# Sums of weight blocks of the seven-product units formed inside the raw weight slot

### What does this kernel compute?

```python
def _swiglu_ffn(x, g_norm, w_gate_up, w_down):
    h = _rms_norm(x, g_norm)
    gate, up = jnp.split(h @ w_gate_up, 2, axis=-1)
    return (jax.nn.silu(gate) * up) @ w_down
...
    # second block
    u = causal_depthwise_conv(h @ ffn_w_up[l].astype(h.dtype), ffn_conv_w[l], ffn_conv_b[l])
    x = x + (jax.nn.silu(u[..., :D_FF]) * u[..., D_FF:]) @ ffn_w_down[l].astype(x.dtype)
```

### Which lines change?

The four sums are formed in place. One instruction over two blocks (with a reversed order of blocks) makes two of them, two more instructions make the others, all in the raw slot of the unit. ScalarE rounds the sums into `wsum_h`, which now lies in the memory of `xth` and `xtl`; VectorE writes the low half of the sums back into the same raw slot, and TensorE reads it there. So the copy of unit U+4 into the slot of a seven-product unit U is issued when TensorE has used U, no longer when VectorE has formed the sums. The issue loop of SyncE is written out, with this wait for the units concerned. The wait for the older unit's use moves from the sums (VectorE) to the rounding of the sums (ScalarE). The products five and seven swap the blocks that they read.

```diff
-        wsum_at = (o_sc + 2048 + SEVEN * 6 * P, o_xh)
-        wsum = [at(f"wsum{i}", [2048], o) for i, o in enumerate(wsum_at)]
-        wsum_l = [at(f"wsum_l{i}", [2048], o, F32R) for i, o in enumerate(wsum_at)]
-        wsum_h = [at(f"wsum_h{i}", [2048], o + 2048, F32R) for i, o in enumerate(wsum_at)]
+        raw_l = at("raw_l", [SLOTS, UNIT], o_raw, F32R)
+        wsum_h = [at(f"wsum_h{i}", [UNIT], o, F32R) for i, o in enumerate((o_xh, o_xl))]
...
         def w_sums(e, i):
-            return (wsum if e < 2 else fwsum)[i % 2], (wsum_h if e < 2 else fwsum_h)[i % 2], (wsum_l if e < 2 else fwsum_l)[i % 2]
+            s = (down_at(e) + sevens(e)[i]) % SLOTS
+            return raw[:, s, :], wsum_h[i % 2], raw_l[:, s, :]
...
-            groups = TOTAL // SLOTS - 1
-            with sp.Fori(0, groups) as t:
-                for j in range(SLOTS):
-
-                    sp.wait_ge(lo_ready, SLOTS * t + j + 1)
-                    sp.dma_start(raw[:, j, :], stream[SLOTS * t + (SLOTS + j)]).then_inc(raw_ready[j], 16)
-            for u in range(SLOTS * (groups + 1), TOTAL):
-                sp.wait_ge(lo_ready, u - SLOTS + 1)
+            for u in range(SLOTS, TOTAL):
+                if is_seven(u - SLOTS):
+                    sp.wait_ge(unit_used, u - SLOTS + 1)
+                else:
+                    sp.wait_ge(lo_ready, u - SLOTS + 1)
                 sp.dma_start(raw[:, u % SLOTS, :], stream[u]).then_inc(raw_ready[u % SLOTS], 16)
...
             def sums_hi(e, i):
                 f, h, _ = w_sums(e, i)
                 act.wait_ge(lo_ready, down_at(e) + sevens(e)[i] + 1)
-                act.activation(h[:, :], f[:, :], ACT.Copy).then_inc(side_hi, 1)
+                act.wait_ge(unit_used, down_at(e) + (sevens(e)[i - 2] + 1 if i >= 2 else 0))
+                act.activation(h[:, :], f, ACT.Copy).then_inc(side_hi, 1)
...
             def sums(e, i):
 
                 U = down_at(e) + sevens(e)[i]
-                s, n = U % SLOTS, made_count(e, 4 * len(sevens(e)) + 3 * i)
-                b12, b11, b22, b21 = (raw[:, s, 512 * b:512 * b + 512] for b in range(4))
-                t1, t3, t2, t4 = (w_sums(e, i)[0][:, 512 * b:512 * b + 512] for b in range(4))
-                if i >= 1:
-                    dve.wait_ge(unit_used, down_at(e) + (SEVEN_POS[i - 2] + 1 if i >= 2 else 0))
-                dve.tensor_tensor(t1, b12, b11, ALU.subtract).then_inc(side_made, 1)
-                dve.tensor_tensor(t3, b22, b12, ALU.subtract).then_inc(side_made, 1)
+                n = made_count(e, 4 * len(sevens(e)) + 3 * i)
+                blocks = raw[:, U % SLOTS, :].rearrange("p (b c) -> p b c", c=512)
+                t1, b22, b21 = blocks[:, 1, :], blocks[:, 2, :], blocks[:, 3, :]
                 dve.wait_ge(side_made, n + 1)
-                dve.tensor_tensor(t2, b22, t1, ALU.subtract).then_inc(side_made, 1)
+                dve.tensor_tensor(blocks[:, 1::-1, :], blocks[:, 0:4:2, :], blocks[:, 1::-1, :],
+                                  ALU.subtract).then_inc(side_made, 1)
+                dve.wait_ge(side_made, n + 2)
+                dve.tensor_tensor(b22, b22, t1, ALU.subtract).then_inc(side_made, 1)
                 dve.wait_ge(side_made, n + 3)
-                dve.tensor_tensor(t4, b21, t2, ALU.subtract).then_inc(lo_ready, 1)
+                dve.tensor_tensor(b21, b21, b22, ALU.subtract).then_inc(lo_ready, 1)
 
             def sums_lo(e, i):
                 f, h, w = w_sums(e, i)
                 dve.wait_ge(side_hi, w_hi_count(e, i + 1))
-                dve.tensor_tensor(w[:, :], f[:, :], h[:, :], ALU.subtract).then_inc(side_lo, 1)
+                dve.tensor_tensor(w, f, h[:, :], ALU.subtract).then_inc(side_lo, 1)
```

More of the change, by code:

```diff
@@ L180, in two_blocks_kernel @@
         fsum_h = at("fsum_h", [2 * 3 * P], o_sc + 2 * 3 * P, F32R)
[L181 to L184, removed]
         fusum = at("fusum", [3, 512], o_sc + 2048)
@@ L1140, in lo @@
                 if is_seven(U):
-                    dve.tensor_tensor(wlo[:, s, 512:UNIT], raw[:, s, 512:UNIT], whi[:, s, 512:UNIT], ALU.subtract)
+                    dve.tensor_tensor(wlo[:, s, 512:UNIT], raw[:, s, 512:UNIT], whi[:, s, 512:UNIT],
+                                  ALU.subtract).then_inc(side_made, 1)
                 else:
@@ L1917, in p5 @@
                 def p5():
-                    split3(b5, sum_h[:, s1], sum_l[:, s1], wh[:, w[0]], wl[:, w[0]], first, last)
+                    split3(b5, sum_h[:, s1], sum_l[:, s1], wh[:, w[1]], wl[:, w[1]], first, last)
                 def p7():
-                    return split3(b7, yth3[:, y, m1], ytl3[:, y, m1], wh[:, w[1]], wl[:, w[1]], first, last)
+                    return split3(b7, yth3[:, y, m1], ytl3[:, y, m1], wh[:, w[0]], wl[:, w[0]], first, last)
                 def p6():
```

### Where does the old version spend its time?

The page is one execution under the profiler, slowest core; times in us unless marked ns, Lnnn a source line. Parts: engine busy times, 40 slices in busy tenths (PEclk is TensorE's granted clock), DMA queues, the critical chain, the costliest instruction groups (busy, mean ns, idle before and its releaser), DMA issues.

```text
span 1214.1 us, 17930 instructions
## 1 busy us (share of the span) xinstructions
PE 1205.5 (99%) x7099; PEld 1048.0 (86%) x7099; DVE 903.9 (74%) x1105; ACT 671.1 (55%) x807; POOL 51.3 (4%) x101
## 2 busy tenths in 40 slices
PE   9999999999999999999999999999999999999998
PEld 7888888888899888888888889999888888999986
DVE  5566465568886685566988986988887998698886
ACT  7655354445466664444648556555655755566553
POOL 2000000000010000000010020000001011000000
PEclk9999999999999999999999999999999999999999
DMA  9644645545654335554555454455574435555550
GB/s 349 232 164 168 223 147 200 194 163 196 243 191 166 131 141 206 207 179 168 193 214 174 139 177 161 152 205 174 174 262 161 140 107 184 191 179 180 196 196 35
DMA packets 32568, 220.40 MB, mean 182 GB/s; under 512 B 3888, under 2 KB 4048, under 8 KB 6768
## 3 DMA queue, kind: packets, MB, share of 16 engines
q1 hardware_dynamic: 29888, 212.33, 49.3%
q0 software_dynamic: 1664, 5.41, 1.3%
q10 hardware_dynamic: 944, 1.64, 0.4%
HBM read 218.31 MB, written 1.05 MB: 181 GB/s over the span
## 4 chain that ended last, share of the span: by engine, by line
PE 92%; DVE 6%; DMA 1%; issue 0%; POOL 0%; ACT 0%; ACTq 0%; POOLq 0%; DVEq 0%
PE acc L1850 20%; PE acc L1852 20%; PE acc L1851 20%; PE tb L1878 3%; PE tb L2521 3%; PE tb L2520 3%; PE acc L2520 3%; PE acc L2521 3%; PE tb L2518 3%; PE acc L2518 3%; DVE cacc L1534 3%; DVE wlo L1143 1%; PE acc L2158 1%; PE acc L2160 1%; PE acc L2161 1%; PE tb L1850 1%
## 5 line engine op out<-in xcount | busy, mean ns | idle before, releaser
L1143 DVE TENSOR_TENSOR wlo<-raw,whi 128x2048 fp32r<-128x2048 f32 x184 | 417.3, 2287 | 131.8 <-ACT whi L592 131.8
L592 ACT ACTIVATE whi<-raw 128x2048 fp32r<-128x2048 f32 (+1 forms) x198 | 368.4, 1882 | 56.5 <-PE acc L1852 43.9
L1850 PE MATMUL acc<-whi,xth 128*128 128x512 f32 x704 | 279.8, 397 | 0.6 <-DVE xtl L1241 0.5
L1852 PE MATMUL acc<-whi,xtl 128*128 128x512 f32 x704 | 274.7, 390 | 0.0
L1851 PE MATMUL acc<-wlo,xth 128*128 128x512 f32 x704 | 274.3, 390 | 0.0
L1850 PE MATMUL acc<-whi,yth 128*128 128x512 f32 (+1 forms) x428 | 169.0, 395 | 0.0
L1852 PE MATMUL acc<-whi,ytl 128*128 128x512 f32 (+1 forms) x428 | 166.6, 389 | 0.0
L1851 PE MATMUL acc<-wlo,yth 128*128 128x512 f32 (+1 forms) x428 | 166.4, 389 | 0.0
L1850 PEld LDWEIGHTS acc<-whi,xth 128*128 128x128 f32 x704 | 132.3, 188 | 28.0 <-DVE wlo L1232 1.3
L1852 PEld LDWEIGHTS acc<-whi,xtl 128*128 128x128 f32 x704 | 132.2, 188 | 28.1
L1851 PEld LDWEIGHTS acc<-wlo,xth 128*128 128x128 f32 x704 | 132.4, 188 | 25.7
(11 more groups left out here) (407 smaller groups left out, 1919.3 us busy)
## 6 DMA issues: line engine op xcount, KB each, us to landing
raw<-in_stream SPq DMA_DIRECT2D x200, 1024.0 KB, 5.0
rb<-in_rel_rows POOLq DMA_DIRECT2D x8, 256.0 KB, 2.9
x<-in_x_in ACTq DMA_DIRECT2D x4, 256.0 KB, 7.4
raw<-in_stream SPq DMA_DIRECT2D x2, 512.0 KB, 9.3
gs_sb<-in_gs_row POOLq DMA_DIRECT2D x1, 1024.0 KB, 7.6
frow<-in_fin_row POOLq DMA_DIRECT2D x2, 512.0 KB, 6.0
raw<-in_stream SPq DMA_DIRECT2D x2, 256.0 KB, 7.0
ws_sb<-in_ws_t POOLq DMA_DIRECT2D x1, 512.0 KB, 7.7
```

Source lines behind the costliest of these rows:

```text
L592: act.activation(whi[:, s, c0:UNIT], raw[:, s, c0:UNIT], ACT.Copy).then_inc(hi_ready, 1)
L1143: dve.tensor_tensor(wlo[:, s, :], raw[:, s, :], whi[:, s, :], ALU.subtract).then_inc(lo_ready, 1)
L1850: pe.matmul(o, xh, wh, start=first, stop=False)
L1852: return pe.matmul(o, xl, wh, start=False, stop=last)
```

### How fast was the old version?

| what | value |
|---|---|
| median of 3 runs | 1215.93 us (1215.68 to 1216.15) |
| span of the profiled execution | 1214.1 us |
| TensorE matmul busy | 1205.5 us (99%) |
| VectorE busy | 903.9 us (74%) |
| ScalarE busy | 671.1 us (55%) |
| DMA | 220.40 MB, mean 182 GB/s |
| TensorE's waits that the profile shows | three, all at the start of the kernel: 1.5, 0.7 and 0.5 us |

### Did it help?

| | before | after |
|---|---|---|
| median | 1215.81 us (1215.53 to 1216.15, 6 runs) | 1219.59 us (1219.07 to 1221.43, 6 runs) |
| span of the profiled execution | 1214.1 us | 1217.3 us |

The account below looks back on a forecast made before the run. TensorE was taken to bound the kernel where the change acts, so its new waits add in full: 2 x 1.8 + 2 = 5.6 us, less a few tenths for slack, gave 1221.2 us, between 1217.0 and 1225.5 us.

Parts of the forecast that it names:

- Fewer instructions on VectorE: Where the change acts: TensorE waits for nothing there, so nothing VectorE saves on sums can shorten the span.
- The late copy: Copy into a seven-product unit's slot starts after TensorE's use, takes 5.0 us; first down stage's fold ends near 328.2, not 323.8.
- the order of VectorE's program: End of first down stage: fold, then unit 11 until 330.4, unit 12 until 332.6 to 333.3 instead of 328.7, then first add.
- The third stage: Third down stage: unit 8 is the last seven-product unit, unit 12 waits for it with less time left; about 2 us.
- The first two stages: First two down stages: about 1.8 us lost in each, from the late first add and unit 7's late low half.
- The add of the first stage: First add, begun at 331.27 before, starts 1.3 to 2.0 us late; TensorE stops for about 1 to 1.6 us.
- The upper end: First down stage: unit 12, its copy queueing behind unit 11's, done by 333.3; the first add 2.0 us late.
- the stop at unit 7: First two down stages: unit 7's low half of the sums comes late by the same lag, perhaps 0.4 us more.
- The other side: Copies land in 3 to 4 us, 2.56 us idle absorbs the lag, time stays 1216.0 us; within 0.2% had chance 0.19.

### Why was the prediction right in its mechanism, and too large in two terms?

The main cause: the copy into the slot of a seven-product unit is issued only when TensorE has used that unit, so that the unit which it brings can be rounded only some 5 us after that, and the delay reaches TensorE through VectorE's program. With this wait alone put into the kernel before, it took 1219.53 us, like the full change (1219.59); with the sums formed in place but the slot given back early it took 1215.62, like the kernel before (1215.81). The forecast was 1221.2 us, 5.3 above the 1215.93 then known; the measured loss was 3.8.

The names used here: a down product reads eleven 1 MB weight units, called 0 to 10, and 11 and 12 are the first two of the next stage. ScalarE rounds a unit, and VectorE then splits off its low part. The fold adds the block results of the seven-product units into `x`; after it VectorE splits units 11 and 12 and then makes the add that TensorE's transpose needs.

- **Fewer instructions on VectorE were held to be worth nothing.** The time agrees: in place, with the slot given back early, the sums gave 0.9998 of the time before, with an interval that holds 1. But VectorE's busy time didn't even fall (904.8 us after, 903.9 before), so that a real saving on VectorE would be worth nothing too stays an argument from TensorE's waits, of which there are none at the seven-product units before the change.
- **The late copy was held to shift a chain: rounding, split, fold, two more splits, first add, transpose.** Right in the first stage, link by link. Unit 10's copy was issued at 313.59 us and let the rounding begin at 318.53, after a copy of 4.92 us, where 5.0 had been taken. This execution ran 0.60 us ahead of the one before; with that added, the rounding began at 319.1 us (forecast 319.2), the fold at 323.3 (323.4), and the split of unit 12 ended at 332.6 (332.6 to 333.3). The Trainium skill puts a copy's time at about 2.0 us fixed plus the bytes at 436 GB/s (DMA: Bandwidth & Descriptors, section Anatomy of one DMA, written for copies that GpSimd issues); for 1 MB that makes an estimate of 4.4 us, a little under the 4.92 measured for this one of SyncE.
- **That the order of VectorE's program carries the delay to TensorE** was read from the timeline, and a run shows it: with copies just as late, but the split of unit 12 moved from ahead of the first add to behind the fourth, the time was 1216.58 us and no transpose waited.
- **The sum was 5.6 us, less a few tenths, and 3.8 was measured (3.72 in the trace).** The third stage was put at 2 us without a working and lost 1.93. There unit 8 is the last seven-product unit, unit 12's own copy stands in the chain (issued at 909.12 us, 4.93 us long), and VectorE had only 0.34 us to spare before the first add. The first two stages were forecast at 1.8 us each and lost 0.92 (0.24 + 0.68) and 0.87 (0.10 + 0.77). Two terms were too large. The add of the first stage was to start 1.3 to 2.0 us late; it was 1.2 (331.89 + 0.60 - 331.27), so the lower end came out and the middle did not. The upper end allowed for unit 12's copy queueing behind unit 11's; but unit 12 could be rounded 2.5 us after unit 11 (326.04 against 323.53), so its split followed unit 11's without a gap, and VectorE's own work, no second copy, set the time of the add. By the same section of the Trainium skill the part that grows with the bytes is an estimate of 2.4 us for 1 MB, and the trace agrees with its 2.5. The other term is the stop at unit 7 for the low half of its sums, taken as 0.4 us more: it is no addition, for what TensorE loses there also moves its later need of the add, so the two overlap. With the wait alone in the kernel before, TensorE's matmuls show no stop at unit 7, yet lose 1.07 us at the transposes of that stage, close to the 0.92 of both stops together.
- **The other side, copies of 3 to 4 us hidden in the idle time before the add,** didn't come about: the copy took 4.92 us, and the 2.56 us of idle time were less than the 4.3 us by which the fold started late.

### What carries over to other kernels?

A buffer that is kept until its last reader is through gives up the time in which it could have been refilled; work in place can have that price even when part of the refilled data is needed only a stage later. Look at what the late data's consumer does next in its program: here unit 12 was not needed before the next stage, but its split stood ahead of an add for which TensorE had 0.4 us to spare. Before taking such a saving, find the idle time of the in-order engine behind the buffer (2.56 us before the add in the first stage, 0.34 in the third) and set it against the length of the copy (4.92 us). Putting the low part elsewhere, so that the slot is released earlier, kept the whole time here but takes that space back; moving the late split behind the urgent adds keeps the space and gave back about 3.0 of the 3.8 us.

### What did the runs show of the hardware that wasn't expected?

Three instructions were no shorter than four. The sums of unit 2 before and after, VectorE's timeline:

```profile
281.24 0.69 DVE L1153 TENSOR_TENSOR wsum<-raw 128x512 f32<-128x512 f32 x1
281.84 0.68 DVE L1154 TENSOR_TENSOR wsum<-raw 128x512 f32<-128x512 f32 x1
282.44 0.69 DVE L1156 TENSOR_TENSOR wsum<-raw,wsum 128x512 f32<-128x512 f32 x1
283.16 0.69 DVE L1158 TENSOR_TENSOR wsum<-raw,wsum 128x512 f32<-128x512 f32 x1
```

```profile
280.75 1.22 DVE L1146 TENSOR_TENSOR raw<-raw 128x1024 f32<-128x1024 f32 x1
282.01 0.69 DVE L1149 TENSOR_TENSOR raw<-raw 128x512 f32<-128x512 f32 x1
282.74 0.69 DVE L1151 TENSOR_TENSOR raw<-raw 128x512 f32<-128x512 f32 x1
```

From first start to last end it is 2.61 us before and 2.68 after. In these rows, instructions that wait for nothing unfinished start 0.60 us apart, though each lasts 0.69; one that waits for the instruction just ahead starts 0.72 us behind it. The double-width instruction over blocks in reversed order takes 1.22 us, as long as one of the same width in plain order in the kernel before:

```profile
L1765 DVE TENSOR_TENSOR xs<-xg,xs 128x1024 fp32r<-128x1024 f32 x4 | 4.7, 1217 | 0.0
```

So the reversed order costs nothing that shows; but each of the two sums behind it now waits for its neighbour, where only the last of the four did before, and at 0.12 us for each such wait that takes back the little that one start less would have saved.
